# First head's maximum moved ahead of the last taps, probabilities scaled on ScalarE, the gated norm's roots as token columns, three MLP groups in column halves

## What was changed

1. VectorE takes the greatest score of head 0 ahead of the taps of the last value unit, and ScalarE its exponentials ahead of that unit's tanh. In the loop VectorE takes the reciprocal of head h's sum ahead of the maximum of head h + 1, and its memset of `prob_t` goes behind `take_solved(0)`.
2. The scaling of the probabilities (66x528) by the reciprocal goes from VectorE to ScalarE.
3. TensorE runs 6 matmuls of 512 columns, whose result nobody reads, ahead of the first merge.
4. Gated norm: the sums of squares are taken as a column for each head with the 66 tokens in partitions (8 matmuls of one column), so that the root and the reciprocal are 66x8; the reciprocals are put on diagonals (66x264, twice), and two matmuls with ones spread them over the partitions; a last multiplication brings them in. Gain and gate are multiplied in before that. A sqrt of one column goes ahead of the recurrence, and the square of each half directly behind its copy.
5. The MLP's last three up groups (of 11) load all weight tiles in halves; before, 2 of 8 tiles in a unit were whole.

```diff
 WHOLE_BLOCKS, WHOLE_BESIDE_DOWN = 3, 2
+HALVED_GROUPS = 3
 WARM = 8
+IDLE = 6
@@ TensorE
                     wait_taken(pe, len(KV) - 1)
+                    for _ in range(IDLE):
+                        nc.tensor.matmul(ps[:, 7, :], sel_r[:, 0, :], nf_hl[:, 0:512], start=True, stop=True)
...
             for n in range(A_UNITS):
                 if n == 1:
+                    pe.wait_ge(sem("o_sq"), 2)
+                    for m in range(HEADS):
+                        mm = nc.tensor.matmul(ps[0:OWN, 7, m:m + 1], own_sq[:, m, :], ones[:, 0:1], start=True, stop=True)
+                    mm.then_inc(sem("o_sum"), 1)
+                if n == 3:
                     for half in range(2):
-                        pe.wait_ge(sem("o_sq"), half + 1)
-                        nc.tensor.matmul(own_pair(0)[:, half, :], ones[:], own_halves(own_sq)[:, half, :],
+                        pe.wait_ge(sem("o_normed"), 4 + half)
+                        nc.tensor.matmul(own_pair(0)[:, half, :], ones[0:OWN, :], own_halves(own_root)[0:OWN, half, :],
                                          start=True, stop=True).then_inc(sem("o_sum"), 1)
...
+                whole = 0 if g >= GROUPS - HALVED_GROUPS else WHOLE_BESIDE_DOWN if g >= DOWN_BEHIND else WHOLE_BLOCKS
...
-                        for cols in tiles_of_block(i, kk * blocks + j, WHOLE_BESIDE_DOWN if g >= DOWN_BEHIND else WHOLE_BLOCKS):
+                        for cols in tiles_of_block(i, kk * blocks + j, whole):
@@ ScalarE
+            def scale_probs(h):
+                act.wait_ge(sem("p_rec"), h + 1)
+                nc.scalar.activation(prob[:, h % 3, :], prob[:, h % 3, :], ACT.Copy, scale=p_rec[:, h:h + 1]
+                                     ).then_inc(sem("prob_scaled"), 1)
...
             for step, *args in STEPS:
+                if step == "silu" and args == [2 * HEADS - 1]:
+                    exponentials(0)
                 if step in do:
                     do[step](*args)
...
             for n in range(FOX_HEADS + 3):
-                if n < FOX_HEADS:
+                if 1 <= n <= FOX_HEADS:
+                    scale_probs(n - 1)
+                if 1 <= n < FOX_HEADS:
                     exponentials(n)
...
+            act.wait_ge(sem("ones"), 1)
+            nc.scalar.activation(own_root[:, 0, 0:1], ones[:, 0:1], ACT.Sqrt)
...
-            for half in range(2):
-                act.wait_ge(sem("o_sum"), half + 1)
-                blocks = slice(half * HH, (half + 1) * HH)
-                nc.scalar.activation(flat(own_root[:, blocks, :]), own_pair(0)[:, half, :], ACT.Sqrt, bias=param("eps"),
-                                     scale=1.0 / DH).then_inc(sem("o_rooted"), 1)
+            act.wait_ge(sem("o_sum"), 1)
+            nc.scalar.activation(r_own, ps[0:OWN, 7, 0:HEADS], ACT.Sqrt, bias=param("eps", rows=OWN), scale=1.0 / DH
+                                 ).then_inc(sem("o_rooted"), 1)
@@ VectorE
+            def greatest(h):
+                dve.wait_ge(sem("scored"), h + 1)
+                nc.vector.tensor_reduce(neg_max[:, h:h + 1], pair(0, OWN), AX.XY, ALU.max, negate=True
+                                        ).then_inc(sem("neg_max"), 1)
...
             for step, *args in STEPS:
+                if step == "taps" and args == [len(KV) - 1]:
+                    greatest(0)
...
             for n in range(FOX_HEADS + 3):
-                if n < FOX_HEADS:
-                    dve.wait_ge(sem("scored"), n + 1)
-                    nc.vector.tensor_reduce(neg_max[:, n:n + 1], pair(0, OWN), AX.XY, ALU.max, negate=True
-                                            ).then_inc(sem("neg_max"), 1)
                 if 1 <= n <= FOX_HEADS:
                     h = n - 1
                     dve.wait_ge(sem("prob_ready"), h + 1)
                     nc.vector.reciprocal(p_rec[:, h:h + 1], p_sum[:, h:h + 1]).then_inc(sem("p_rec"), 1)
-                    dve.wait_ge(sem("p_rec"), h + 1)
-                    nc.vector.tensor_scalar(prob[:, h % 3, :], prob[:, h % 3, :], p_rec[:, h:h + 1], None, ALU.mult
-                                            ).then_inc(sem("prob_scaled"), 1)
-                if n == 0:
-                    nc.vector.memset(prob_t[:], 0.0).then_inc(sem("zeroed"), 1)
-                elif n == 2:
+                if 1 <= n < FOX_HEADS:
+                    greatest(n)
+                if n == 2:
...
                 if (n - MERGES_FROM + 1) % len(TAKE_STAGES) == 0 and 0 <= n - MERGES_FROM + 1 < 2 * len(TAKE_STAGES):
                     take_solved((n - MERGES_FROM + 1) // len(TAKE_STAGES))
+                if n == 1:
+                    nc.vector.memset(prob_t[:], 0.0).then_inc(sem("zeroed"), 1)
...
             for half in range(2):
                 blocks = slice(half * HH, (half + 1) * HH)
-                dve.wait_ge(sem("o_rooted"), half + 1)
-                nc.vector.reciprocal(own_root[:, blocks, :], own_root[:, blocks, :]).then_inc(sem("o_normed"), 1)
-                dve.wait_ge(sem("o_normed"), 2 * half + 1)
-                nc.vector.scalar_tensor_tensor(o_raw[:, blocks, :], o_raw[:, blocks, :], param("gdn_norm"),
-                                               own_root[:, blocks, :], ALU.mult, ALU.mult).then_inc(sem("o_normed"), 1)
-                dve.wait_ge(sem("o_normed"), 2 * half + 2)
-                nc.vector.tensor_tensor(ob[:, blocks, :], o_raw[:, blocks, :], z[:, blocks, :], ALU.mult
+                nc.vector.scalar_tensor_tensor(ob[:, blocks, :], o_raw[:, blocks, :], param("gdn_norm"), z[:, blocks, :],
+                                               ALU.mult, ALU.mult).then_inc(sem("o_normed"), 1)
+            dve.wait_ge(sem("o_rooted"), 1)
+            nc.vector.reciprocal(r_own, r_own).then_inc(sem("o_normed"), 1)
+            dve.wait_ge(sem("o_normed"), 3)
+            for half in range(2):
+                blocks = slice(half * HH, (half + 1) * HH)
+                nc.vector.tensor_tensor(own_root[0:OWN, blocks, :], const("ident", OWN, OWN).unsqueeze(1).broadcast_to([OWN, HH, OWN]),
+                                        r_own[:, blocks].unsqueeze(2).broadcast_to([OWN, HH, OWN]), ALU.mult
+                                        ).then_inc(sem("o_normed"), 1)
+            for half in range(2):
+                dve.wait_ge(sem("o_sum"), 2 + half)
+                blocks = slice(half * HH, (half + 1) * HH)
+                nc.vector.tensor_tensor(flat(ob[:, blocks, :]), flat(ob[:, blocks, :]), own_pair(0)[:, half, :], ALU.mult
                                         ).then_inc(sem("ob"), 1)
```

More of the change, by code:

```diff
@@ L381, in build_trunk @@
         v_tok = v_mem[:].rearrange("p (t c) -> p t c", t=NT)
+        r_own = r_rows[0:OWN, 0:HEADS]
         st = [m_mem[0:R_END, i * L:(i + 1) * L] for i in range(4)]
@@ L1374, in fox_in @@
                 nc.scalar.copy(mask_r[0:OWN, :], mask_raw).then_inc(sem("mask_r"), 1)
[L1376 to L1382, removed]
             def exponentials(h):
@@ L1391, in exponentials @@
                                      accum_out=p_sum[:, h:h + 1]).then_inc(sem("prob_ready"), 1)
+            def scale_probs(h):
+                act.wait_ge(sem("p_rec"), h + 1)
+                nc.scalar.activation(prob[:, h % 3, :], prob[:, h % 3, :], ACT.Copy, scale=p_rec[:, h:h + 1]
+                                     ).then_inc(sem("prob_scaled"), 1)
+            do = dict(send=send, load=load, mask=load_mask, fox_in=fox_in, first=first, selects=selects_in, gates=gates, gate_exps=gate_exps, take=take, silu=silu, k_sq=k_sq,
+                      fk_sq=fk_sq, fk_root=fk_root, fk_split=fk_split, q_sq=q_sq, fq_sq=fq_sq,
+                      own_take=own_take, q_tanh=q_tanh, q_norm=q_norm, fq_norm=fq_norm, head_g=head_g,
+                      split=lambda u: split(u) if u >= 2 else None)
+            for step, *args in STEPS:
+                if step == "silu" and args == [2 * HEADS - 1]:
+                    exponentials(0)
+                if step in do:
+                    do[step](*args)
             def take_turned(h):
@@ L1459, in _ @@
                     act.wait_ge(sem("z_woven"), 1)
-                nc.scalar.copy(flat(o_raw[:, half * HH:(half + 1) * HH, :]), ps[:, 2 + half, 0:HH * OWN]
-                               ).then_inc(sem("o_raw"), 1)
-            for half in range(2):
                 blocks = slice(half * HH, (half + 1) * HH)
+                nc.scalar.copy(flat(o_raw[:, blocks, :]), ps[:, 2 + half, 0:HH * OWN]).then_inc(sem("o_raw"), 1)
                 act.wait_ge(sem("o_raw"), half + 1)
                 nc.scalar.activation(own_sq[:, blocks, :], o_raw[:, blocks, :], ACT.Square).then_inc(sem("o_sq"), 1)
-            for half in range(2):
-                act.wait_ge(sem("o_sum"), half + 1)
-                blocks = slice(half * HH, (half + 1) * HH)
-                nc.scalar.activation(flat(own_root[:, blocks, :]), own_pair(0)[:, half, :], ACT.Sqrt, bias=param("eps"),
-                                     scale=1.0 / DH).then_inc(sem("o_rooted"), 1)
```

(3 more changed lines are left out.)

## What the kernel has to compute

```python
# attention branch, for each of 8 heads (66 own queries against the 528 tokens of the window)
s = einsum('bqhd,bkhd->bhqk', q, k) * scale + F[q] - F[k]
p = softmax(where(mask, s, NEG_INF), axis=-1)
out_a = einsum('bhqk,bkhd->bqhd', p, v)

# gated DeltaNet, for each chunk: a triangular system, then a recurrence over chunks
A = (kb @ k.T) * decay_strict + eye
u_hat = triangular_solve(A, v * beta);  w = triangular_solve(A, kb * exp(G))
U = u_c - w_c @ S;  o = qg_c @ S + a_c @ U;  S = S * g_c + kd_c.T @ U
o_b = rmsnorm(o_b, gdn_norm_g) * silu(gz)        # over the 128 channels of a head
y_b = o_b @ w_branch_b

mixed = gates_a * y_a + gates_b * y_b
h_res = h_res + mixed @ w_out
up = causal_dwconv(rmsnorm(h_res, norm2_g) @ w_up, ffn_conv_w)
h_res = h_res + (silu(u_gate) * u_val) @ w_down
```

## Where the time went without the edit

| | before |
|---|---|
| time, median of 2 runs | 455.37 us (453.54 to 457.19) |
| the profiled execution | 451.94 us |
| its span, slowest core (5) | 450.1 us |
| spans of the 8 cores | 441.1 to 450.1 us |
| mean granted TensorE clock, cores 5 and 4 | 0.964 and 0.984 |
| busy: PE, DVE, ACT, POOL | 92%, 59%, 30%, 30% |
| granted clock, 247 to 253 us and 257 to 263 us | 0.50, and 0.50 to 0.54 |
| granted clock, 336 to 338, 340 to 346, 346 to 348 us | 1.00, 0.50 to 0.52, 1.00 |
| DMA share, 330 to 420 us; 430 to 440 us | 0.98 to 1.02; 0.01 |
| chain that ended last: PE, DVE, ACT, issue | 79%, 7%, 3%, 5% |

### Its profile

How to read it: one execution, slowest core, us unless ns; L and a number is a source line. 1 busy time by engine, 2 the same in 40 slices (tenths; PEclk the granted TensorE clock), 3 DMA queues, 4 the chain that set the end, 5 groups by cost and what they waited for, 6 DMA issues and landing times.

```text
span 450.1 us, 12672 instructions; the slowest of 8 cores (441.1 to 450.1 us)
## 1 busy us (share of the span) xinstructions
PE 414.0 (92%) x5576; PEld 379.3 (84%) x5576; DVE 265.9 (59%) x496; ACT 136.6 (30%) x240; POOL 135.5 (30%) x168
## 2 busy tenths in 40 slices
PE   3969999996999999999997699999988999999996
PEld 2759999886999999999996577899977899887782
DVE  4975588759445836376866868599932124324332
ACT  3825744354333641223322255412130020000000
POOL 4142233222016998898865500100000000000000
PEclk9999999999799999999999679999996999999999
DMA  7952642615073426546345700399189999999600
GB/s 199 313 186 67 216 157 85 229 30 206 2 223 80 155 81 234 150 143 227 156 155 141 220 3 1 118 329 386 61 282 325 325 331 325 326 330 351 266 3 23
DMA packets 32516, 83.74 MB, mean 186 GB/s; under 512 B 12445, under 2 KB 12445, under 8 KB 32461
## 3 DMA queue, kind: packets, MB, share of 16 engines
q1 hardware_dynamic: 25952, 79.83, 52.3%
q10 hardware_dynamic: 5965, 1.23, 1.5%
q0 software_dynamic: 544, 1.87, 1.4%
HBM read 81.56 MB, written 1.36 MB: 184 GB/s over the span
## 4 chain that ended last, share of the span: by engine, by line
PE 79%; DVE 7%; issue 5%; DMA 4%; ACT 3%; ACTq 1%; SPq 1%; POOL 0%; DVEq 0%
PE ps L707 26%; PE ps L1138 13%; PE ps L783 7%; PE ps L1087 7%; PE ps L1151 4%; DMA x_in<-in_x_t 3%; PE ps L1013 2%; PE ps L1040 2%; PE ps L1053 2%; PE ps L1024 2%; PE ps L803 2%; PE ps L900 2%; PE ps L865 2%; DMA sel_raw<-in_selects 1%; DVE conv_out L1658 1%
## 5 line engine op out<-in xcount | busy, mean ns | idle before, releaser
L707 PE MATMUL ps<-h_hi,w_hi 128*128 128x268 f32 (+1 forms) x384 | 84.4, 302 | 2.2 <-DVE h_lo L1508 1.8
L707 PE MATMUL ps<-h_lo,w_hi 128*128 128x268 f32 (+1 forms) x384 | 80.2, 291 | 0.0
L707 PE MATMUL ps<-h_hi,w_lo 128*128 128x268 f32 (+1 forms) x384 | 80.0, 290 | 0.0
L707 PEld LDWEIGHTS ps<-h_hi,w_hi 128*128 128x128 f32 x384 | 61.9, 195 | 5.2 <-issue 2.9
L642 POOL TENSOR_TENSOR w_lo<-ring,w_hi 128x1024 fp32r<-128x1024 f32 x17 | 41.3, 2431 | 72.6 <-ACT w_hi L1181 72.2
L707 PEld LDWEIGHTS ps<-h_lo,w_hi 128*128 128x128 f32 x384 | 61.8, 194 | 0.0
L707 PEld LDWEIGHTS ps<-h_hi,w_lo 128*128 128x128 f32 x384 | 61.5, 193 | 0.0
L1658 DVE SCALAR_TENSOR_TENSOR conv_out<-ps,prm,conv_out 128x528 f32<-128x528 f32 x48 | 36.8, 768 | 17.0 <-ACT conv_out L1256 15.8
L783 PE MATMUL ps<-h_own,ring 128*64 128x66 f32 (+1 forms) x1152 | 37.7, 226 | 0.0
L783 PEld LDWEIGHTS ps<-h_own,ring 128*64 128x64 f32 x1152 | 35.8, 139 | 1.9 <-issue 0.2
L1181 ACT CAST w_hi<-ring 128x1024 fp32r<-128x1024 f32 x24 | 25.0, 1042 | 32.8 <-PE ps L707 23.9
(11 more groups left out here) (303 smaller groups left out, 761.5 us busy)
## 6 DMA issues: line engine op xcount, KB each, us to landing
ring<-in_w_units SPq DMA_DIRECT2D x76, 512.0 KB, 6.2
late<-in_w_units SPq DMA_DIRECT2D x16, 1024.0 KB, 20.7
merge_mem<-in_w_units SPq DMA_DIRECT2D x6, 1024.0 KB, 20.8
score_mem<-in_w_units SPq DMA_DIRECT2D x4, 1024.0 KB, 14.9
m_mem<-in_w_units SPq DMA_DIRECT2D x4, 1024.0 KB, 18.0
v_mem<-in_w_units SPq DMA_DIRECT2D x2, 1536.0 KB, 20.5
x_in<-in_x_t SPq DMA_DIRECT2D x4, 528.0 KB, 11.1
key_mem<-in_w_units SPq DMA_DIRECT2D x2, 1024.0 KB, 16.0
```

Of the source, the lines that this page charges most:

```text
L707: mm = nc.tensor.matmul(out[:, half, :], a(s, k), x[:, k, HALO - halo + half * HL:HALO + (half + 1) * HL], start=start and n == 0, stop=st ...
```

## Measured

The kernel now needs 3.0% less time.

The kernel after takes 440.32 us (median of 11 runs) where the kernel before took 453.9 us (10 runs, same chips): ratio 0.9696, 95% interval 0.9651 to 0.9741, about 13.8 us less. The ratio and its interval are taken without slow executions, in which the cores of one die run at a lower clock (two of the 11, at 456.7 and 467.1 us). The forecast was 442 us.

A forecast was written before the change was run, and what follows sets the result against it. The prediction took TensorE to set the pace wherever the change acts, with its remaining waits on the path. Gains of about 6, 5.4 and 3.7 us sum to 15; less 2, 455.4 - 13 = 442 us, range 436 to 448.

The forecast's parts named there:

- 15 us of gains: Whole kernel: sum of about 6 us at heads and first merge, 5.4 at the gated norm, 3.7 in the last groups.
- took 2 off: Whole kernel: 2 us deducted for waits elsewhere in the head loop and weights landing later than TensorE asks for them.
- The head loop was forecast at 6 us: Heads and first merge: an earlier first merge and part of the lost clock coming back, together about 6 us.
- the first merge 4 to 5 us earlier: Head loop: waits of 3.64 and 3.04 us overlap in effect; less the unused matmuls, the merge comes 4 to 5 us earlier.
- the clock worth 1 to 2: Head loop: granted clock was 0.50 for some 6 us behind the wait; 1 to 2 us of that comes back.
- The price of the unused matmuls: Before the first merge: the unused matmuls booked as a cost of one to two and a half microseconds.
- the scaling delays the merge: Head loop: scaling on ScalarE takes a 3.08 us operation from VectorE, so the solved blocks are turned earlier.
- The norm was forecast at 5.4 us: Gated norm and `b`: two reciprocals of 1.80 us go; shorter stall and faster `b` together save 5.4 us.
- 2.6 us of it was to be stall: Between `a` and `b`: scaled output ready about when the last `a` unit ends, saving about 2.6 us.
- 2.8 us clock: `b` products: 14.27 us, partly at clock 0.50, against 11.43 for `out` of the same shape; 2.8 us saved without the stall.
- The last groups were forecast at 3.7 us: MLP's last up groups: two units take 1.97 us instead of 2.59, 0.62 saved for each of six pairs, 3.7 us.
- weights that land late: Weights landing later than TensorE now asks for them: part of the 2 us taken off, with waits elsewhere in the head loop.

## Looking back

### Why the prediction was right, and what in it was off

**The outcome.** The kernel went from 453.9 to 440.3 us because waits of TensorE in two places closed, at the start of the head loop and at the gated norm, and because its clock, which had fallen to 1.2 GHz behind each of these waits, then stayed at 2.4 GHz on most cores; lighter loading of weights in the last MLP groups added the rest. By stages, in medians of the cores, the head loop gives 5.8 us (43.0 to 37.2), the norm and `b` 4.7 us (24.1 to 19.4), the last groups 2.5 us (52.6 to 50.1), and nothing else moves by more than 0.1. With the head part alone put back (head 0's maximum, the scaling on VectorE, no unused matmuls), the kernel took 0.9835 of the time before instead of 0.9696, 6.3 us more.

That the sum came out within 2 us is in part luck. The forecast booked 15 us of gains and took 2 off; the stages gave 13.0, and the kernel times 13.6. The norm gave 0.7 and the last groups 1.2 us less than forecast, about what had been taken off for other causes.

**The head loop was forecast at 6 us, and 5.8 was measured.** The forecast had the first merge 4 to 5 us earlier, and the clock worth 1 to 2. The first merge started 5.0 us earlier, 10.2 us behind the last window product instead of 15.2, and the rest of the loop ran 0.9 us shorter (unrounded 4.95 and 0.89).

**The price of the unused matmuls had the wrong sign.** The forecast booked them as a cost of 1 to 2.5 us and did not say that the clock needs them. They do delay the first merge by 0.6 us, but without them seven of eight cores fell to 1.2 GHz, and the loop took 38.6 us instead of 37.2. Closing the waits from 3.6 us to 1.6 and less was not enough; with the unused matmuls in what is left, no core of the kernel after fell there. The head loop's sum came out right all the same, because gain and cost were booked together. (In kernel times this 1.4 us is not resolved: 0.9718 against 0.9696, each to 0.5%.)

**That the scaling delays the merge was read rightly, but from one core and not to its cause.** The forecast took the 3.08 us of one core, without a price of its own. In the kernel before, the first scaling took 3.08 or 3.09 us on four cores and 1.06 to 1.48 on the other four; the later ones take 0.49. Put back on VectorE in the new order, the first took 1.44 us, which delayed the first merge by 0.6 us and the loop by another 1.2. The long scalings are those that began while GpSimd ran a memset: in three kernels, all 24 of them end 0.28 or 0.29 us behind the end of a memset. The Trainium skill, "GPSIMD Engine Reference", section "Specifications", says that GpSimd and VectorE share their interfaces to SBUF and contend when VectorE runs in a mode that uses two ports. The traces agree that they contend: the scaling is two to six times longer beside the memsets. No run took the memsets away.

In the old order this met the clock. Where TensorE ran the second head's scores at 1.2 GHz, the scaling began 10.5 us behind the last window product instead of 9.3 to 9.8, ran into two more memsets, and the first merge came 16.6 us behind the window products instead of 13.8. This is so on the four cores with the long scaling, and on seven more with the head part put back. How the 5.0 us divide between the earlier maximum and the moved scaling is therefore not shown, since the 0.6 us was measured in the new order alone. What the traces do show of the maximum is that the second head's scores start without the wait of 3.64 us.

**The norm was forecast at 5.4 us, and gave 4.7 up to the output projection.** 2.6 us of it was to be stall, 2.8 us clock, and taken one by one both came out: in medians `b` started 2.4 us earlier and ran 2.9 us shorter. That the second half is clock is shown by a kernel with the old norm and unused matmuls in its wait: `b` started as late as before, and ran 12.4 us instead of 15.5, at a granted clock of 1.00. But not every core got both. On two the clock fell to 1.2 GHz at 321 and 323 us, about at the first `a` product, and `a` to `b` took 9.3 us instead of 6.2; one of them, core 0, was the slowest of the chip. What made it fall there is open: the six other cores ran the same instructions up to that point without it. On a third, core 2, TensorE stood still inside the first weight unit of `b`, and the clock fell at 330.7 us, behind that wait; `b` to `out` took 15.5 us:

```profile
327.25 0.52 PE L1092 MATMUL ps<-ob,ring 128*64 128x66 f32 x11
329.14 3.50 PE L1092 MATMUL ps<-ob,ring 128*64 128x66 f32 x41 [1.37 <-issue]
```

Two more cores waited 0.82 and 0.28 us in that unit. All three stand ahead of the same matmul and end 1.4 to 1.6 us behind a transfer on the instruction queue; they are waits for instructions, as in the MLP below. With all this the average core gained 4.0 us from `a` to `out`.

**The last groups were forecast at 3.7 us, and gave 2.5.** This is the term that was mis-sized. A pair of weight units of the up products, all in column halves, fell from 2.59 us to 1.87, not to 1.97 as forecast, which for six pairs is 4.3 us. But every core then waited 1.0 to 2.1 us once in these groups, and core 1 another 0.6.

**Time was given back, as forecast, but not for weights.** The forecast took 2 us off for waits that come up elsewhere in the head loop and for weights that land late. On average a core of the kernel after waits 1.5 us in the MLP (0.45 before). The waits stand inside units: the long one of each core comes behind 26 of a pair's 64 records (a float32 matmul leaves two), and a unit has 32, while the program makes TensorE wait for weights only ahead of a unit. What stands ahead of each of them is the end of a transfer of 16 KB on the instruction queue. The kernel after, the long wait of each core in the last groups, worked out from the packets of that queue:

```
core   TensorE idle         instruction transfer ended   resumed after
0      416.73 to 417.97     416.5                        1.50 us
1      410.80 to 412.31     410.8                        1.51
2      414.63 to 415.61     414.0                        1.58
3      413.98 to 415.49     414.2                        1.29
4      408.53 to 409.78     408.2                        1.62
5      413.40 to 414.91     413.5                        1.39
6      409.95 to 412.01     410.5                        1.49
7      414.23 to 415.36     414.0                        1.33
```

Over the eight kernels profiled the traces have 70 waits of 0.25 us or more in TensorE's products of the MLP from 366 us on, and all 70 end 1.18 to 1.66 us behind such a transfer, though these come 3.2 to 8.6 us apart. Some of them the profile puts down to a VectorE operation of the convolution, which it infers; the distance to the transfer is the same. They also stand at the same places of the program. Counted in TensorE's own records, matmuls and weight loads together, from the start of the kernel, each of the 70 waits comes behind record 9001, 9253, 9503, 9753, 10002, 10503, 10753 or 11003, give or take 2, in all eight kernels, though what they compute there differs. The long wait of the kernel after comes behind record 10753 on all eight cores, the waits inside `b` behind 7731. These places are 249 to 252 records apart, or twice that, and the queue moves 45 transfers for 11292 records, one for 251. So the waits come where one block of instructions ends and the next begins.

The DMA view of core 5 of the kernel after for 412.4 to 413.6 us shows the one transfer among the weights' packets, which keep the engines full:

```profile
q1 hardware_dynamic: 135, 0.49, 101.6%
q8 instruction: 1, 0.02, 5.2%
```

So TensorE ran out of instructions: halves need more of them in less time (a pair leaves 64 matmul records in 1.87 us instead of 56 in 2.59), while their transfers go among those of the weights. Of the 70, 66 begin while weights are still moving and the other four within 1.4 us behind. The Trainium skill, "Runtime: NRT & Kernel Launch", section "Instruction fetch mechanics", says that a sequencer fetches instructions in blocks of 16 KiB by a DMA queue of its own, and that the cost of crossing into a block is mostly hidden. The trace agrees on both the size, 16384 bytes for every packet of the queue, and the blocks, by the places above. That it is mostly hidden holds in the mixed units of the last groups, where with these alone put back no wait above 0.3 us was left; in the halves it does not.

The same waits are where earlier gains are given back. With the norm part alone put back the average core took 4.6 us longer from `a` to `out`, but then spent 1.3 us less between its first down product and its last up product, and the kernel lost only 2.7 us (0.9756 against 0.9696, intervals of 0.4% on each side, which overlap). That the instruction transfers are late because weights fill the DMA engines is inferred from this and from when the waits begin; no kernel with less traffic was run.

### What to carry to other kernels

Where TensorE sets the pace, price a wait on it with what the clock takes behind it: at the norm, a wait of 3.5 us cost 2.9 us more in the products that followed, and matmuls without use in the wait saved that part. Closing a wait only partly may leave the clock's price whole; fill the rest, and judge by the granted clock of all cores, since the slowest core of the kernel after was one whose clock had fallen in the norm. Read an operation's length on all cores before booking it: the same scaling took 1.06 us on one core and 3.09 on another. When small instructions are made faster, look for waits within a block of products that no semaphore explains and compare them with the transfers on the instruction queue, and with their place in the count of the engine's records, before blaming the weights.

### What was not expected of the hardware

- The same code, at the same place, lost different amounts to the clock on different cores of one execution: in the head loop of the kernel before, three cores ran twice 6.8 us at 1.2 GHz, one twice 3.4 us, four once 3.4 us, and the stage took 40.1 to 46.0 us. With six unused matmuls and shorter waits it took 37.2 us on all eight. The Trainium skill, "TensorE: Matmul & The Clock Gate", section "HAM oscillation — how this bites in real kernels", says that waits between bursts of matmuls drop the clock and that the next burst then starts slow; the granted clock of 0.50 behind both waits, and 1.00 where they were filled, agrees.
- TensorE resumed 1.18 to 1.66 us behind the landing of an instruction block in 70 of 70 waits of 0.25 us or more in the MLP, and all 70 stood at eight places of its instruction stream, 249 to 252 records apart or twice that.
- A multiplication of 66x528 on VectorE that began beside a GpSimd memset ended 0.28 or 0.29 us behind the end of a memset, 24 times of 24 and whatever its start, so that it took 1.06 to 3.09 us instead of 0.49.
- Matmuls with a single moving column are not free: eight of them (x16 records) took 1.05 us of the chain on core 5 at 2.4 GHz, about 0.13 us each, where the 16 products of 66 columns with half tiles just ahead of them took 1.09 us.
